# A decoder trunk on eight cores: the last down projection by quarters of tokens, with its weights resident

## What was changed

The down projection of the last layer's second half is computed one quarter of 512 tokens after the other: all eight output tiles of quarter 0, then all eight of quarter 1. As every weight tile is used in both quarters, eight whole tiles (WL, 22 chunks, 704 KB each) are held in SBUF, in room of HA, WD, YFX0 and XA that is free by then. GpSimd issues five of these loads during the up projection (at chunks 12, 14, 16, 19 and 20, the first three ahead of later WS loads) and three after the last product, in place of three half tiles at chunk 14 and thirteen after the last product. Squares, statistics, root, scaling, residual add and stores of that half work on 512 tokens at a time; the root of quarter 0 is made after the second tile of quarter 1. Quarter 0 is scaled, added and stored while quarter 1 is multiplied. The output of the last half leaves in sixteen stores of 256 KB, instead of eight of 512 KB.

```diff
@@ -1478,6 +1478,81 @@
             if part:
                 weave.tick()
 
+    LASTN = [(NL - 1, "ffn_post", 1, tq) for tq in range(2)]
+
+    def pe_stat_last(pe, tq):
+        nm = LASTN[tq]
+        tile = ("norm", nm)
+        b, emptied = bk.open_tile(tile, hold=True)
+        for c in range(8):
+            for w in bk.due("pe", ("sq", nm, c), *(emptied if c == 0 else [])):
+                pe.wait_ge(*w)
+            pe.matmul(ps[b], MEAN, SQY[:, bk.slot("sqy", (nm, c)), 0:TB], start=c == 0, stop=c == 7).then_inc(
+                *bk.hit("full", ("sq_used", nm, c), *([("full", tile)] if c == 7 else [])))
+            yield
+        bk.close_tile(tile)
+
+    def pe_down_last(pe, weave):
+        l = NL - 1
+        for tq in range(2):
+            at = {}
+            for oc, part in DOWN:
+                tile = ("y", l, "ffn_post", 1, oc, tq)
+                b, emptied = at.get(oc) or bk.open_tile(tile)
+                at[oc] = (b, [])
+                for gc in range(HG * part, HG * part + HG):
+                    for w in bk.due("pe", ("wl", oc), *emptied, ("g", l, 1, gc)):
+                        pe.wait_ge(*w)
+                    mm = pe.matmul(ps[b], WL[oc][:, gc, :], G[:, gc, tbs(tq)], start=gc == 0, stop=gc == NGC - 1)
+                if part:
+                    mm.then_inc(*bk.hit("full", ("full", tile)))
+                    weave.tick()
+                    if oc == 0:
+                        weave.add(pe_stat_last(pe, tq), 1)
+        weave.finish()
+
+    def act_down_last(act, weave):
+        l = NL - 1
+        for tq in range(2):
+            nm = LASTN[tq]
+            for oc in range(8):
+                tile = ("y", l, "ffn_post", 1, oc, tq)
+                slot, prev = bk.take("sqy", 2, (nm, oc))
+                for w in bk.due("act", ("full", tile), *[("sq_used", *key) for key in prev]):
+                    act.wait_ge(*w)
+                act.activation(out=SQY[:, slot, 0:TB], in_=ps[bk.bank(tile)], func=AF.Square).then_inc(*bk.hit("sq", ("sq", nm, oc)))
+                act.copy(out=yf(1, oc)[:, tbs(tq)], in_=ps[bk.bank(tile)]).then_inc(*bk.hit("y", tile, ("emptied", tile)))
+                weave.tick()
+            if tq == 0:
+                weave.add(act_last_root(act, tq), 1)
+        weave.finish()
+        act_root(act, LASTN[1], TB)
+
+    def act_last_root(act, tq):
+        act_root(act, LASTN[tq], TB)
+        yield
+
+    def dve_post_last(dve, tq):
+        l = NL - 1
+        nm = LASTN[tq]
+
+        def scale(c):
+            for w in bk.due("dve", ("rs", nm), ("y", l, "ffn_post", 1, c, tq)):
+                dve.wait_ge(*w)
+            y = yf(1, c)[:, tbs(tq)]
+            dve.scalar_tensor_tensor(out=y, in0=y, scalar=par(l, "g_ffn_post", c), in1=RS[:, bk.slot("rs", nm), 0:TB],
+                                     op0=ALU.mult, op1=ALU.mult).then_inc(
+                *bk.hit("ynorm", ("ynorm", nm, c), *([("rs_used", nm)] if c == 7 else [])))
+
+        scale(0)
+        for c in range(8):
+            if c < 7:
+                scale(c + 1)
+            for w in bk.due("dve", ("ynorm", nm, c)):
+                dve.wait_ge(*w)
+            dve.tensor_tensor(out=XH[1][:, c, tbs(tq)], in0=XH[1][:, c, tbs(tq)], in1=yf(1, c)[:, tbs(tq)], op=ALU.add).then_inc(
+                *bk.hit("x", ("x", nm, c)))
+
     def act_up(act, weave, l, h):
         for gc, which in UP:
             cc = gc + NGC * which
@@ -1573,20 +1648,41 @@
             pool.wait_ge(*w)
         pool.tensor_tensor(out=G[:, gc, :], in0=conv_buf(gc, 0), in1=conv_buf(gc, 1), op=ALU.mult).then_inc(*bk.hit("g", ("g", l, h, gc)))
 
+    def pool_wl(pool, oc):
+
+        if oc < 2:
+            before = [("y_used", NL - 1, "ffn_post", 0, 3)]
+        elif oc == 2:
+            before = [("wd_used", NL - 1, n) for n in range(len(DOWN) - 3, len(DOWN))]
+        elif oc < 5:
+            before = [("y_used", NL - 1, "ffn_post", 0, 7)]
+        else:
+            before = [("out", 0, 4)]
+        for w in bk.due("pool", *before):
+            pool.wait_ge(*w)
+        pool.dma_start(out=WL[oc], in_=dr["w_dn"][NL - 1, oc]).then_inc(*bk.hit("wl%d" % oc, ("wl", oc), by=16))
+
     def pool_ffn(pool, l, h):
         nd = len(DOWN)
+        last = (l, h) == (NL - 1, 1)
         for gc in range(NGC):
             n = wts.index[("up", l, h, gc, 0)]
             pool_feed(pool, n + 4)
             if gc:
                 pool_product(pool, l, h, gc - 1)
             pool_feed(pool, n + 5)
-            if gc == 14:
+            if gc == 14 and not last:
                 for n in range(3):
                     pool_wd(pool, l, nd * h + n)
+            if last and gc in (12, 14, 16, 19, 20):
+                pool_wl(pool, (12, 14, 16, 19, 20).index(gc))
         pool_product(pool, l, h, NGC - 1)
-        for n in range(3, nd):
-            pool_wd(pool, l, nd * h + n)
+        if last:
+            for oc in range(5, 8):
+                pool_wl(pool, oc)
+        else:
+            for n in range(3, nd):
+                pool_wd(pool, l, nd * h + n)
 
 
 
@@ -1637,9 +1733,12 @@
                     weave.add(pe_stat_x(pe, (l + 1, "mix_pre", 0)), 7, 4)
                 pe_up(pe, weave, l, 1)
                 weave.finish()
-                weave.add(pe_stat_y(pe, (l, "ffn_post", 1)), 1)
-                pe_down(pe, weave, l, 1)
-                weave.finish()
+                if l + 1 < NL:
+                    weave.add(pe_stat_y(pe, (l, "ffn_post", 1)), 1)
+                    pe_down(pe, weave, l, 1)
+                    weave.finish()
+                else:
+                    pe_down_last(pe, weave)
 
         @block.scalar
         def _(act):
@@ -1690,8 +1789,11 @@
                     weave.add(act_pre(act, (l + 1, "mix_pre", 0)), 6, 4)
                 act_up(act, weave, l, 1)
                 weave.finish()
-                act_down(act, weave, l, 1)
-                act_root(act, (l, "ffn_post", 1))
+                if l + 1 < NL:
+                    act_down(act, weave, l, 1)
+                    act_root(act, (l, "ffn_post", 1))
+                else:
+                    act_down_last(act, weave)
 
         @block.vector
         def _(dve):
@@ -1733,7 +1835,8 @@
                 weave.finish()
                 if l + 1 < NL:
                     run(dve_pre(dve, (l + 1, "mix_pre", 0)))
-            run(dve_post(dve, (NL - 1, "ffn_post", 1), yf))
+            for tq in range(2):
+                dve_post_last(dve, tq)
 
         @block.gpsimd
         def _(pool):
@@ -1756,12 +1859,18 @@
                 for h in range(2):
                     sp_project(sp, l, h)
                 sp_mix(sp, l)
-            for h in range(2):
+            for c in range(8):
+                for w in bk.due("sp", ("x", (NL - 1, "ffn_post", 0), c)):
+                    sp.wait_ge(*w)
+                sp.dma_start(out=dr["outT"][c * 128:(c + 1) * 128, hts(0)], in_=XH[0][:, c, :]).then_inc(
+                    *bk.hit("outa" if c < 5 else "out", ("out", 0, c), by=16))
+            for tq in range(2):
                 for c in range(8):
-                    for w in bk.due("sp", ("x", (NL - 1, "ffn_post", h), c)):
+                    for w in bk.due("sp", ("x", LASTN[tq], c)):
                         sp.wait_ge(*w)
-                    sp.dma_start(out=dr["outT"][c * 128:(c + 1) * 128, hts(h)], in_=XH[h][:, c, :]).then_inc(*bk.hit("out", ("out",), by=16))
-            sp.wait_ge(bk.handles["out"], 16 * 16)
+                    sp.dma_start(out=dr["outT"][c * 128:(c + 1) * 128, tbs(2 + tq)], in_=XH[1][:, c, tbs(tq)]).then_inc(*bk.hit("out", ("out", 1, c), by=16))
+            sp.wait_ge(bk.handles["outa"], 5 * 16)
+            sp.wait_ge(bk.handles["out"], 19 * 16)
 
 
 def sbuf_map(nc):
@@ -1772,6 +1881,7 @@
     def put(name, shape, dtype, offset):
         n = int(np.prod(shape[1:])) * (4 if dtype == F32 else 2)
         t[name] = nc.alloc_sbuf_tensor_at(name, shape, dtype, offset=offset)[:]
+        t[name + "_at"] = offset
         return offset + n
 
     o = base
@@ -1854,6 +1964,12 @@
     o = put("UU", [128, 2, HT], F32, o)
     o = put("FIX", [128, 2 * NGC, 3], F32, o)
     t["YFX"] = [t["YFX0"], t["YFX1"]]
+    t["WL"] = []
+    for base, n in ((t["HA_at"], 2), (t["WD_at"], 1), (t["YFX0_at"], 2), (xa, 3)):
+        for i in range(n):
+            name = "WL%d" % len(t["WL"])
+            put(name, [128, NGC, 128], BF16, base + i * NGC * 256)
+            t["WL"].append(t[name])
     return t
```

(4 more changed lines are left out.)

## The program it belongs to

```python
D_MODEL, SEQ, DEPTH, D_FF = 1024, 2048, 2, 2816

def rms_norm(x, g):
    return x * lax.rsqrt(jnp.mean(jnp.square(x), -1, keepdims=True) + EPS) * g
...
    for l in range(DEPTH):
        ...                                   # token mixing, then cross-attention into 256 memory tokens
        h = rms_norm(x, g_ffn_pre[l])
        u = causal_dwconv(h @ w_up[l], ffn_conv_w[l], ffn_conv_b[l])   # width 3
        gt, up = jnp.split(u, 2, axis=-1)
        y = (jax.nn.gelu(gt) * up) @ w_down[l]
        x = x + rms_norm(y, g_ffn_post[l])
    return x
```

## The kernel as it stood

| what | value |
|---|---|
| time, median of 3 runs | 2168.53 us (2162.6 to 2170.31) |
| profiled execution: its own time | 2167.96 us |
| its span (slowest core, core 6) | 2166.4 us |
| spans of the eight cores | 2149.2 to 2166.4 us |
| busy share of the span: TensorE, VectorE, ScalarE, GpSimd | 93%, 59%, 54%, 23% |
| chain that ended last: TensorE, VectorE, ScalarE, DMA | 73%, 9%, 8%, 2% |
| last down projection, first to last matmul | 2060.0 to 2138.7 us |
| load of half a down tile (352 KB as written), median to landing | 4.6 us |
| load of an up tile (256 KB as written), median to landing | 4.0 us |

### Profiler output for the unedited kernel

The page is one execution under the profiler, slowest core; times in us unless marked ns, Lnnn a source line. Parts: engine busy times, 40 slices in busy tenths (PEclk is TensorE's granted clock), DMA queues, the critical chain, the costliest instruction groups (busy, mean ns, idle before and its releaser), DMA issues.

```text
span 2166.4 us, 34363 instructions; the slowest of 8 cores (2149.2 to 2166.4 us)
## 1 busy us (share of the span) xinstructions
PE 2009.6 (93%) x12320; PEld 950.6 (44%) x12320; DVE 1271.4 (59%) x1297; ACT 1168.2 (54%) x1577; POOL 499.9 (23%) x530
## 2 busy tenths in 40 slices
PE   3989999999989999999989988999999999999995
PEld 1434555454434444444434445545543444444342
DVE  2567675463569732887066757746353986089703
ACT  2334887765555624665133468866665563265521
POOL 1112121200034521444011211111001443044410
PEclk9999999999999999999999989999999999999997
DMA  9567226651035643575467652456101465345643
GB/s 226 101 131 156 71 66 188 90 88 20 1 54 73 94 75 51 108 128 92 67 122 164 122 132 72 167 97 112 27 1 25 70 96 73 60 83 107 103 63 102
DMA packets 147108, 199.15 MB, mean 92 GB/s; under 512 B 59392, under 2 KB 82176, under 8 KB 146944
## 3 DMA queue, kind: packets, MB, share of 16 engines
q0 software_dynamic: 67168, 114.34, 35.8%
q1 hardware_dynamic: 62880, 78.42, 11.6%
q10 hardware_dynamic: 16896, 4.20, 0.9%
HBM read 272.99 MB, written 20.97 MB: 136 GB/s over the span
## 4 chain that ended last, share of the span: by engine, by line
PE 73%; DVE 9%; ACT 8%; issue 6%; DMA 2%; POOL 1%; SPq 1%; DVEq 0%; ACTq 0%; POOLq 0%
PE psum L353 24%; PE psum L1476 14%; PE psum L342 8%; PE psum L1317 5%; PE psum L1292 5%; PE psum L738 3%; PE psum L450 2%; PE psum L777 2%; PE psum L215 2%; PE psum L227 2%; PE psum L780 1%; PE psum L813 1%; DVE XA L315 1%; DVE HA L294 1%; PE psum L758 1%
## 5 line engine op out<-in xcount | busy, mean ns | idle before, releaser
L353 PE MATMUL psum<-HB,WS 128*128 128x512 bf16 x1408 | 310.6, 381 | 12.6 <-DVE GT L1533 9.9
L353 PE MATMUL psum<-HA,WS 128*128 128x512 bf16 x1408 | 310.7, 382 | 7.9 <-ACT RS L239 6.0
L1476 PE MATMUL psum<-G,WD 128*128 128x512 bf16 x1408 | 308.5, 379 | 0.0
L392 ACT ACTIVATE SQY<-psum 128x1024 bf16<-128x1024 f32 x96 | 98.3, 1024 | 354.4 <-PE psum L1476 250.4
L1574 POOL TENSOR_TENSOR G<-GT,UU 128x1024 bf16<-128x1024 f32 x88 | 217.4, 2470 | 203.8 <-ACT GT L1508 126.5
L1529 DVE SCALAR_TENSOR_TENSOR GT<-psum,PAR,GT 128x1023 f32<-128x1023 f32 x88 | 112.5, 1279 | 240.8 <-ACT GT L1498 240.4
L353 PEld LDWEIGHTS psum<-HB,WS 128*128 128x128 bf16 x1408 | 137.2, 98 | 183.0 <-issue 22.6
L353 PEld LDWEIGHTS psum<-HA,WS 128*128 128x128 bf16 x1408 | 137.5, 98 | 177.0 <-issue 15.8
L1476 PEld LDWEIGHTS psum<-G,WD 128*128 128x128 bf16 x1408 | 137.8, 98 | 166.1
L371 POOL DMA_DIRECT2D WS<-w_up x176 | 98.4, 559 | 465.0 <-PE psum L353 360.6
L861 ACT ACTIVATE PP<-psum 128x1024 bf16<-128x1024 f32 (+2 forms) x128 | 121.0, 952 | 27.4 <-PE psum L738 27.3
(11 more groups left out here) (180 smaller groups left out, 3178.7 us busy)
## 6 DMA issues: line engine op xcount, KB each, us to landing
WS<-w_up POOLq DMA_DIRECT2D x176, 256.0 KB, 4.0
WD<-w_dn POOLq DMA_DIRECT2D x64, 352.0 KB, 4.6
WS<-w_in POOLq DMA_DIRECT2D x64, 256.0 KB, 5.1
VR<-vd SPq DMA_DIRECT2D x24, 512.0 KB, 4.5
XA<-xT SPq DMA_DIRECT2D x16, 512.0 KB, 11.0
XB<-xT SPq DMA_DIRECT2D x16, 512.0 KB, 14.6
WS<-w_out POOLq DMA_DIRECT2D x32, 256.0 KB, 4.5
WK<-w_mkv POOLq DMA_DIRECT2D x16, 512.0 KB, 10.4
```

The costliest lines, as they stand in the source:

```text
L353: mm = pe.matmul(ps[b + tq], WS[:, s, kc, :], rhs(kc, tq), start=kc == 0, stop=kc == 7)
L1476: mm = pe.matmul(ps[b + tq], WD[:, n % 3, i, :], G[:, gc, tbs(tq)], start=gc == 0, stop=gc == NGC - 1)
```

## Expected

TensorE was taken to bound the down projection and a serial tail the end. From 2168.5 us, 12.0 came off for the tail, 0.5 was added for a stall and 1 came off for loads: 2156 us, range 2149 to 2164.

## Measured

Faster: a run takes 0.62% less time than it did.

The changed kernel took 2153.99 us (median of 10 runs, lowest 2149.04), the kernel before 2169.42 us in the 10 runs beside it. The ratio is 0.9938 with a 95% interval of 0.9924 to 0.9952, so 13.4 us less (0.0062 x 2169.42), between 10.4 and 16.5. Some executions of every kernel here were disturbed; the medians above include them and the ratios leave them out, so kernels are compared by ratios (the medians of the undisturbed ones are 2150.7 and 2163.9 us).

The account below looks back on a forecast made before the run.

Parts of the forecast that it names:

- the tail: Behind the last down matmul: only 512 tokens remain after the change, 15.7 us instead of 27.7, a gain of 12.0.
- the start of the down projection: Quarter 0 needs G's last chunk near 2067, GpSimd finishes it at 2067.2: a stall of about 0.5 us.
- Eight pairs of 512-wide scale and add: In the tail: about 1.27 us a pair instead of 2.33, eight taking 10.2 us.
- The last store: At the end of the tail: the 256 KB store should end about 2.7 us later, against 3.1 before.
- The table load: In the tail ahead of Ln: the 1.28 us load goes, since quarter 0 has already brought the table in.
- what the loads give back: Up projection: spread loads replace a burst costing up to 3.8 us, giving back 1 us net, one stall for another.
- The way to a slower kernel: Up projection: three 704 KB loads each stall TensorE 3.8 us (11.4), late last product costs 3: 2171 us.

## Looking back

### Why the prediction was right, and which term was too small

The forecast was 2156 us (2149 to 2164), from 12.0 us gained in the tail, 0.5 lost at the start of the down projection and 1 gained net in the up projection. Measured were 2153.99 us and a ratio of 0.9938 (0.9924 to 0.9952). The forecast gain was 12.5 us; the ratio gives 13.4 us (10.4 to 16.5), and the mean span of the eight cores fell by 14.2 us. The two large effects were forecast in kind, the tail nearly in size and the loads far too small; that the time came within 2 us all the same is partly luck, as the error of 3.5 us in that term is of the size of the measurement's own uncertainty.

- **The main cause: half of the last norm left the tail.** The forecast said that only 512 tokens remain behind the last down matmul, 15.7 us instead of 27.7. The tail measured 16.1 us on the slowest core (16.3 as the mean of eight, against 27.9). With the changed kernel as it is but quarter 0's norm held until all matmuls were done, the tail was 27.6 us again, 11.3 more, and the ratio to the kernel before rose to 0.9976 (0.9957 to 0.9996). By the times that is 8 of the 13.4 us (0.0038 of 2169), with intervals wide enough for the 11 of the traces: most of the gain by either.
- **The pieces of the tail.** Eight pairs of 512-wide scale and add were put at 10.2 us and took 10.2. The last store was put at 2.7 and took 2.8. VectorE was put at 2.8 us behind the last matmul and started after 3.2. The operations shrank as assumed, by 0.42 to 0.43 us each (Ln from 1.11 to 0.69, Exp from 1.06 to 0.63), and with the 1.28 of the table load that alone gives 2.8. What the sum left out are two waits for TensorE's statistics matmuls: the last square starts 0.32 us after the last down matmul instead of 0.10, as it waits for the matmul that frees its buffer, and Ln waits 0.20 us for the last one, which was over before the table load ended in the kernel before.
- **The table load.** The forecast said that it would leave the tail, as quarter 0 has already brought the table in. It did: 1.28 us, now in the middle of quarter 1. The Trainium skill ("ScalarE: Activation LUTs", section "What ACT_TABLE_LOAD costs") gives about 1283 ns for the load, and the trace agrees. The same section adds a drain of about 1380 ns for each switch; in the kernel before, the copy ended at 2140.77, the load ran from 2140.79 to 2142.07 and Ln started at 2142.08, so the switch took 1.3 us here and not 2.66, and the measurement decides.
- **The start of the down projection.** 0.5 us was expected for the wait on the last chunk's product. TensorE waited 0.30 us for it, and the whole down projection took 79.6 instead of 78.9 us, +0.7. Another 0.2 us are one more statistics matmul that lies inside it now, 13 instead of 12; the last 0.2 are not accounted for.
- **The step that was mis-sized: what the loads give back.** The forecast said 1 us net, "one stall for another". The up projection of the last half went from 166.5 to 162.0 us in the mean of eight cores, 4.5 us. The forecast saw the old stall (up to 3.8 us in its window; the record has 4.35) but supposed that the new loads would cost nearly as much. Two things were missing. The new stalls stayed small: 0.8 to 2.9 us at most on a core, against 3.3 to 5.6 before, although each of the three loads moves 704 KB; they came one at a time, two chunks apart, and the latest load of an up tile on the slowest core landed 9.7 us after its issue instead of 12.9. And the old stall had a second price: behind it the granted clock was 0.53 for 3.6 us on the slowest core, near the lower of its two levels (1.2 and 2.4 GHz), up matmuls took up to 634 ns instead of 379, and the ten tiles after it took 36.38 us instead of 34.83, 1.55 us more. In the mean of eight cores 3.1 of the 4.5 us were less waiting and 1.4 the clock. With the burst of three transfers put back into the changed kernel, the up projection took 166.6 us, every core showed the slower matmuls again, and the ratio was 0.9956 (0.9937 to 0.9976), which the times alone can't tell from the whole change. With the three loads of the kernel before merely spread over chunks 12, 14 and 16, it took 160.5 us, no matmul was slower than 380 ns, and the ratio was 0.9983 (0.9957 to 1.0008). So up to 6.0 us were to be had from the loads. Whether the larger transfers of the change cost the 1.5 us between 160.5 and 162.0 is open: with the loads untouched and only the norm cut in quarters, the up projection took 165.1 us instead of 166.5, so single executions differ by as much.
- **The way to a slower kernel** that the forecast named, each of the three large loads stalling TensorE like the old burst, did not come about: the longest single stall was 2.9 us, on one core, and the late last product cost 0.30 us and not 3.
- **Finer pieces alone were not the cause.** With only the norm and the stores by quarters, and the matmuls in their old order, the ratio was 0.9994 (0.9962 to 1.0026) and the tail 28.2 us: both quarters of the last output tile end together, so little can start early (VectorE 0.9 us sooner), and sixteen short pairs take 20.3 us where eight long ones took 18.7.

### What to carry to other kernels

When the last stage is a reduction over output channels and then elementwise work, look at which loop is outermost: with tokens outermost, all but the last block of tokens is normed and stored behind the matmuls, and only one block is left in the tail; cutting the pieces smaller without turning the loops gained nothing here. What allows it here is that the weights stay resident, so work out from the traces where the room and the load time come from. Where small loads feed TensorE, try large prefetches one at a time between them, and not three at once as in the kernel before, and count a stall at its full price, with the slower matmuls behind it.

### What the runs showed of the hardware that was not expected

A stall of TensorE had an echo. In the kernel before and in the changed one with the burst put back, all sixteen cores had one stall of 3.3 to 6.0 us with matmuls of 631 to 634 ns in the same up projection, where 379 ns is the duration at a granted clock of 1.00 (2.4 GHz); in the changed kernel, with stalls up to 2.9 us, none was over 380 ns. The Trainium skill ("TensorE: Matmul & The Clock Gate", section "Why this matters for your kernels") says that idle gaps between bursts of matmuls bring the clock back to its lower level; the granted clock agrees: 0.53 in the 3.6 us behind the stall of the kernel before, and 0.50 in the 2.5 us behind that of the changed one with the burst put back, near the lower level of 1.2 GHz. The length of the longest stall alone does not decide it here: with quarter 0's norm held to the end, one core had slower matmuls with 2.17 us as its longest stall, and with only the norm by quarters another had none with 3.24 us. What does decide it stays open.

During the up projection seven of VectorE's eight residual adds on XA took 3.37 us, and the eighth 1.21, as the adds of the same shape in the tail do (1.22). In the kernel before on core 6 (durations are min/median/max ns):
```profile
L315 DVE TENSOR_TENSOR XA<-XA,HA x4: 3367/3376/3381, 1917.2 to 1961.9; 128x1024 f32<-128x1024 f32 x4
L315 DVE TENSOR_TENSOR XA<-XA,YFX x4: 1214/3370/3376, 1976.7 to 2019.9; 128x1024 f32<-128x1024 f32 x4
```
and the last slow add and the fast one, each with the product of GpSimd beside it:
```profile
2005.46 3.12 POOL L1574 TENSOR_TENSOR G<-GT,UU 128x1024 bf16<-128x1024 f32 x1 [1.86 <-ACT GT L1508]
2006.28 3.38 DVE L315 TENSOR_TENSOR XA<-XA,YFX 128x1024 f32<-128x1024 f32 x1
...
2019.88 1.21 DVE L315 TENSOR_TENSOR XA<-XA,YFX 128x1024 f32<-128x1024 f32 x1
2020.27 3.03 POOL L1574 TENSOR_TENSOR G<-GT,UU 128x1024 bf16<-128x1024 f32 x1 [1.86 <-ACT GT L1508]
```
The seven slow adds start while a product runs, and each ends 1.08 us after that product's end, on all eight cores of the kernel before and of the changed one. The fast one starts 0.39 us ahead of its product, and the product takes 3.03 us, where the last product of the half took 2.34. That reads as if the one that starts second waits for the first; no run here moved the products away to test it. From 1900 to 2010 us the adds on XA are 21% of the chain that ended last, so this is a thing to try next.
